# The front of a delta rule moved to the end of the turn before, its mask moved to GpSimd, its inverse levels spread over 17 steps

## The edit

The key products (`kk`) and the transposes of the keys (`k_to_rows`) of pair `i` go from steps 0 and 1 of turn `i + 1` to steps 29 and 28 of turn `i`, with the sums of squares (ScalarE, step 29), the scale (VectorE, step 30), the decayed product `AT` and `kd` (step 31) and the packing (ScalarE, step 31). The exponential of the decay goes from step 31 to step 12, and the causal mask is added by GpSimd. The silu of q goes from step 27 to 19 (through `tmp`), that of k from 28 to 26. The inverse has a table of its own: levels at steps 2, 4, 6, 8, 11 and 13 and the last two products at 15 and 16, before at 7 to 17 and at 19 and 20; the scan begins at step 20, before at 21.

```diff
+STAGE = {0: 0, 1: 1, 2: 2, 3: 3, 6: 4, 7: 5, 8: 6, 10: 8, 20: 18, 21: 19, 22: 20, 23: 21, 24: 22, 25: 23, 28: 26, 29: 27}
+LEVEL = {0: FIRST, 2: 5, 4: 7, 6: 9, 8: 11, 11: 13, 12: 14, 13: 15, 15: 16, 16: 17}
 def stage_at(k):
-    return k if k < 4 else k - 3 if k >= 19 else k - 2 if 6 <= k < 18 else FIRST if k == 5 else None
+    return STAGE.get(k)
+def level_at(k):
+    return LEVEL.get(k)
...
+            def causal(p):
+                pool.wait_ge(sem("G_in"), 32 * p + 32)
+                if p:
+                    pool.wait_ge(sem("ATc"), p)
+                    pool.wait_ge(sem("QKm"), p)
+                pool.tensor_tensor(Em[:], G[:], four(cst[:, C_CAUSAL:C_CAUSAL + P]), ALU.add).then_inc(sem("am"), 1)
...
                     decay_in(p + 1)
+                    causal(p + 1)
                     unit_blocks(p + 1)
...
-            def kk_qk(p):
-                pe.wait_ge(sem("silk"), p + 1)
-                if not isinstance(p, int) or p:
-                    pe.wait_ge(sem("on"), p)
+            def kk(p):
...
+            def qk(p):
                 pe.wait_ge(sem("silq"), p + 1)
-                pe.wait_ge(sem("am"), p + 1)
+                pe.wait_ge(sem("ATc"), p + 1)
...
             def k_to_rows(p):
+                pe.wait_ge(sem("silk"), p + 1)
...
+            def key_stage(k, i):
+                if k == 28:
+                    k_to_rows(i)
+                elif k == 29:
+                    kk(i)
...
                     cols_quarter(pos, k, k % 8, 2 * ((s + 1) % 2))
+                    key_stage(k, i)
                     if chain:
                         chain_stage(stage_at(k), i - 1, True)
+                        level_stage(level_at(k), i - 1)
                     att_stage(k - ATT_LAG, i, chain)
...
             def qk_front(k, i):
-                if k == 26:
-                    act.activation(flat(Em[:]), flat(cq[:]), ACT.Tanh, scale=0.5).then_inc(sem("tanh"), 1)
-                elif k == 27:
-                    act.activation(flat(AT[:]), flat(ck[:]), ACT.Tanh, scale=0.5).then_inc(sem("tanh"), 1)
-                elif k == 31:
+                if k == 12:
                     act.wait_ge(sem("am"), i + 1)
...
+                elif k == 18:
+                    act.activation(flat(tmp[:]), flat(cq[:]), ACT.Tanh, scale=0.5).then_inc(sem("tanh"), 1)
+                elif k == 25:
+                    act.activation(flat(AT[:]), flat(ck[:]), ACT.Tanh, scale=0.5).then_inc(sem("tanh"), 1)
+                elif k == 29:
+                    act.wait_ge(sem("k_rows"), i + 1)
...
+                elif k == 31:
+                    act.wait_ge(sem("ATc"), i + 1)
+                    for q in range(4):
+                        R = quadrant(q)
+                        r = act.activation(VU[R, 0], AT[R, :, R], ACT.Copy)
+                    r.then_inc(sem("packed"), 1)
...
             def qk_front(k, i):
-                if k in (27, 28):
+                if k in (19, 26):
...
-                elif k == 29:
-                    dve.tensor_tensor(Em[:], G[:], four(cst[:, C_CAUSAL:C_CAUSAL + P]), ALU.add).then_inc(sem("am"), 1)
+                elif k == 30:
+                    dve.wait_ge(sem("k_sum"), i + 1)
...
+                elif k == 31:
+                    dve.wait_ge(sem("KK"), i + 1)
+                    dve.wait_ge(sem("E"), i + 1)
+                    dve.wait_ge(sem("b_scale"), i + 1)
...
```

More of the change, by code:

```diff
@@ L540, in _ @@
             unit_blocks(0)
+            causal(0)
             for p in range(PAIRS):
@@ L543, in _ @@
                 if p + 1 < PAIRS:
+                    pool.wait_ge(sem("egb"), p + 1)
                     pool.wait_ge(sem("am"), p + 1)
-                    pool.wait_ge(sem("egb"), p + 1)
                     decay_in(p + 1)
+                    causal(p + 1)
                     unit_blocks(p + 1)
@@ L754, in inv_level @@
                     pe.wait_ge(sem("seed"), p + 1)
+                    pe.wait_ge(sem("beside"), p + 1)
                 if n:
@@ L848, in att_turn @@
                 if n == 1:
-                    pe.wait_ge(sem("pTE"), i + 1)
+                    pe.wait_ge(sem("p_cols"), 2 * i + 1)
                 m = sE if n == 0 else sO
@@ L852, in att_turn @@
                     tr = pe.transpose(C[:, 3, r * P:r * P + P], m[:, r, :], ident[:])
-                tr.then_inc(sem(f"pt{n}"), 1)
+                tr.then_inc(sem("p_turned"), 1)
             def att_pv(i):
-                pe.wait_ge(sem("pTO"), i + 1)
+                pe.wait_ge(sem("p_cols"), 2 * i + 2)
                 for n in range(2):
@@ L866, in chain_stage @@
                 if k == 0:
-                    kk_qk(p)
-                elif k == 1:
-                    k_to_rows(p)
+                    qk(p)
                 elif k == 2:
@@ L873, in chain_stage @@
                     q_to_rows(p)
[L874 to L879, removed]
                 elif k in (18, 21):
@@ L889, in chain_stage, with level_stage @@
                     o_to_cols(p)
+            def level_stage(k, p):
+                if k in (5, 7, 9, 11, 13, 15):
+                    inv_level(p, (k - 5) // 2)
+                elif k == 16:
+                    inv_last_y(p)
+                elif k == 17:
+                    inv_last_x(p)
+            def key_stage(k, i):
[3 more added lines that the diff above has]
+                    kk(i)
             def att_stage(k, i, chain):
@@ L935, in _ @@
                     chain_stage(stage_at(LAST_AT[n]), PAIRS - 1, False)
+                    level_stage(level_at(LAST_AT[n]), PAIRS - 1)
             for c in range(4):
@@ L1147, in qk_front @@
             def qk_front(k, i):
-                if k == 26:
-                    act.wait_ge(sem("conv0"), 2 * i + 2)
-                    act.activation(flat(Em[:]), flat(cq[:]), ACT.Tanh, scale=0.5).then_inc(sem("tanh"), 1)
-                elif k == 27:
-                    act.wait_ge(sem("conv1"), 2 * i + 2)
-                    act.activation(flat(AT[:]), flat(ck[:]), ACT.Tanh, scale=0.5).then_inc(sem("tanh"), 1)
-                elif k == 31:
+                if k == 12:
                     act.wait_ge(sem("am"), i + 1)
@@ L1160, in qk_front @@
                     r.then_inc(sem("E"), 1)
+                elif k == 18:
+                    act.wait_ge(sem("conv0"), 2 * i + 2)
+                    act.activation(flat(tmp[:]), flat(cq[:]), ACT.Tanh, scale=0.5).then_inc(sem("tanh"), 1)
+                elif k == 25:
+                    act.wait_ge(sem("conv1"), 2 * i + 2)
+                    act.activation(flat(AT[:]), flat(ck[:]), ACT.Tanh, scale=0.5).then_inc(sem("tanh"), 1)
+                elif k == 29:
+                    act.wait_ge(sem("k_rows"), i + 1)
+                    for x in range(4):
+                        r = act.activation(w[:, x // 2, x % 2, :], C[:, 2, x * P:x * P + P], ACT.Square,
+                                           accum_out=row[:, 0, x:x + 1])
+                    r.then_inc(sem("k_sum"), 1)
+                elif k == 31:
+                    if isinstance(i, int):
+                        act.wait_ge(sem("y_zero"), 1)
+                    act.wait_ge(sem("ATc"), i + 1)
[3 more added lines that the diff above has]
+                    r.then_inc(sem("packed"), 1)
+                    for q in range(0, 4, 2):
+                        r = act.activation(VU[quadrant(q), 1], AT[quadrant(q), :, quadrant(q + 1)], ACT.Copy, scale=-1.0)
+                    r.then_inc(sem("beside"), 1)
             def chain_k(k, p):
@@ L1172, in chain_k @@
                 elif k == 1:
[L1174 to L1177, removed]
                     act.wait_ge(sem("G_in"), 32 * p + 32)
@@ L1182, in chain_k @@
                     act.activation(k1[:], ck[:, :, P:T], ACT.Copy).then_inc(sem("k1"), 1)
[L1183 to L1187, removed]
-                elif k == 3:
[L1189 to L1195, removed]
+                elif k == 3:
                     act.wait_ge(sem("v_rows"), p + 1)
@@ L1220, in chain_k @@
                     act.wait_ge(sem("silz"), p + 1)
+                    if not isinstance(p, int):
+                        act.wait_ge(sem("silq"), p + 2)
                     for h in range(2):
@@ L1235, in inverse_k @@
                                    ACT.Copy).then_inc(sem("vu_out"), 1)
+                elif k == 14:
+                    act.wait_ge(sem("vu_out"), nth("vu_out", 4, p))
+                    for q in range(4):
+                        R = quadrant(q)
+                        act.activation(Um[R, :, R], VU[R, 2], ACT.Copy)
                 elif k == 15:
@@ L1264, in att_k @@
                 elif k == 13:
-                    act.wait_ge(sem("pt0"), i + 1)
-                    act.activation(pTE[:], C[:, 3, :], ACT.Copy).then_inc(sem("pTE"), 1)
+                    act.wait_ge(sem("p_turned"), 2 * i + 1)
+                    act.activation(pTE[:], C[:, 3, :], ACT.Copy).then_inc(sem("p_cols"), 1)
                 elif k == 14:
-                    act.wait_ge(sem("pt1"), i + 1)
```

(49 more changed lines are left out.)

## What the kernel has to compute

```python
    gcum = jnp.cumsum(g, axis=-1)
    decay = jnp.exp(jnp.where(causal, gcum[..., :, None] - gcum[..., None, :], -jnp.inf))
    k_beta = k * beta[..., None]
    a_mat = jnp.einsum('bnhid,bnhjd->bnhij', k_beta, k) * decay * strict
    rhs = jnp.concatenate([v * beta[..., None], k_beta * jnp.exp(gcum)[..., None]], axis=-1)
    sol = lax.linalg.triangular_solve(eye + a_mat, rhs, left_side=True, lower=True,
                                      unit_diagonal=True)
    u, w = sol[..., :dv], sol[..., dv:]
    qk = jnp.einsum('bnhid,bnhjd->bnhij', q, k) * decay
    def step(state, inp):
        q_i, k_i, u_i, w_i, qk_i, d_i = inp
        v_new = u_i - jnp.einsum('bhcd,bhde->bhce', w_i, state)
        o_i = jnp.einsum('bhcd,bhde->bhce', q_i, state) + jnp.einsum('bhij,bhje->bhie', qk_i, v_new)
        state = state * d_i[..., None, None] + jnp.einsum('bhcd,bhce->bhde', k_i, v_new)
        return state, o_i
```

## The kernel as it stood

| | |
|---|---|
| median of 3 runs | 1932.82 us (1932.26 to 1934.65) |
| the profiled execution, its own time | 1932.75 us |
| its span | 1930.9 us |
| granted TensorE clock | 0.998 |
| TensorE busy | 1908.9 us, 99% |
| VectorE busy | 1273.1 us, 66% |
| ScalarE busy | 1023.4 us, 53% |
| GpSimd busy | 49.6 us, 3% |
| DMA | 349.62 MB, mean 181 GB/s |

### One profiled run, no edit

The page is one execution under the profiler, slowest core; times in us unless marked ns, Lnnn a source line. Parts: engine busy times, 40 slices in busy tenths (PEclk is TensorE's granted clock), DMA queues, the critical chain, the costliest instruction groups (busy, mean ns, idle before and its releaser), DMA issues.

```text
span 1930.9 us, 27778 instructions
## 1 busy us (share of the span) xinstructions
PE 1908.9 (99%) x9545; PEld 1607.1 (83%) x9545; DVE 1273.1 (66%) x2261; ACT 1023.4 (53%) x2068; POOL 49.6 (3%) x80
## 2 busy tenths in 40 slices
PE   9999999999999999999999999999999999999997
PEld 7888888888888888888888788888888888888886
DVE  6658888888888756565665786555555555555555
ACT  4446665666566655455444554545444444444443
POOL 1000000000000000000000000000000000000000
PEclk9999999999999999999999999999999999999999
DMA  8666555455535557566566456555565565655552
GB/s 315 207 159 190 135 136 136 132 129 132 145 117 129 181 173 245 195 202 202 189 236 206 153 198 197 194 192 182 191 196 185 186 195 181 226 202 196 196 194 89
DMA packets 204178, 349.62 MB, mean 181 GB/s; under 512 B 6768, under 2 KB 73024, under 8 KB 203088
## 3 DMA queue, kind: packets, MB, share of 16 engines
q1 hardware_dynamic: 200704, 334.00, 52.6%
q0 software_dynamic: 3264, 14.47, 4.7%
q10 hardware_dynamic: 144, 0.26, 0.0%
HBM read 344.32 MB, written 2.10 MB: 179 GB/s over the span
## 4 chain that ended last, share of the span: by engine, by line
PE 89%; DVE 5%; issue 2%; ACT 2%; DMA 1%; DVEq 0%; ACTq 0%; POOL 0%; SPq 0%; POOLq 0%
PE dense L602 23%; PE dense L604 23%; PE dense L603 23%; PE dense L590 8%; PE dense L592 4%; PE chain L760 1%; DVE lo L1422 1%; DMA raw<-in_w_in_dram 1%; PE chain L842 1%; ACT hi L1077 1%; PE chain L1027 0%; PE chain L852 0%; PE chain L719 0%; PE chain L860 0%; DVE AT L1680 0%
## 5 line engine op out<-in xcount | busy, mean ns | idle before, releaser
L1422 DVE TENSOR_TENSOR lo<-raw,hi 128x512 fp32r<-128x512 f32 x1252 | 849.2, 690 | 518.9 <-ACT hi L1077 516.5
L1077 ACT ACTIVATE hi<-raw 128x512 fp32r<-128x512 f32 x1252 | 773.2, 630 | 620.2 <-PE dense L604 596.9
L602 PE MATMUL dense<-hi,xs 128*128 128x512 f32 x1376 | 539.7, 392 | 1.7 <-DVE xs L1970 1.1
L604 PE MATMUL dense<-lo,xs 128*128 128x512 f32 x1376 | 535.9, 389 | 0.0
L603 PE MATMUL dense<-hi,xs 128*128 128x512 f32 x1376 | 535.5, 389 | 0.0
L590 PE MATMUL dense<-xs,hi 128*128 128x512 f32 x1024 | 380.3, 410 | 1.0
L602 PEld LDWEIGHTS dense<-hi,xs 128*128 128x128 f32 x1376 | 258.4, 188 | 55.3 <-DVE xs L1970 2.0
L604 PEld LDWEIGHTS dense<-lo,xs 128*128 128x128 f32 x1376 | 258.3, 188 | 54.2
L603 PEld LDWEIGHTS dense<-hi,xs 128*128 128x128 f32 x1376 | 258.5, 188 | 52.4
L592 PE MATMUL dense<-xs,lo 128*128 128x256 f32 x1024 | 286.3, 280 | 0.0
L590 PEld LDWEIGHTS dense<-xs,hi 128*128 128x128 f32 x1024 | 192.6, 188 | 44.4 <-issue 5.2
(11 more groups left out here) (317 smaller groups left out, 1435.9 us busy)
## 6 DMA issues: line engine op xcount, KB each, us to landing
raw<-in_w_in_dram SPq DMA_DIRECT2D x115, 1024.0 KB, 5.1
raw<-in_w_ffn_gate_dram SPq DMA_DIRECT2D x44, 1024.0 KB, 5.0
raw<-in_w_ffn_up_dram SPq DMA_DIRECT2D x44, 1024.0 KB, 5.0
raw<-in_w_ffn_down_dram SPq DMA_DIRECT2D x44, 1024.0 KB, 5.0
raw<-in_w_br_att_dram SPq DMA_DIRECT2D x16, 1024.0 KB, 5.2
raw<-in_w_br_dn_dram SPq DMA_DIRECT2D x16, 1024.0 KB, 5.0
raw<-in_w_out_dram SPq DMA_DIRECT2D x16, 1024.0 KB, 5.1
raw<-in_w_ple_gate_dram SPq DMA_DIRECT2D x16, 1024.0 KB, 5.0
```

The source lines that it names most:

```text
L602: pe.matmul(o, ah, hi[:, s, :], start=(k == 0), stop=False)
L604: mm = pe.matmul(o, ah, lo[:, s, :], start=False, stop=(k == nk - 1))
L1077: act.activation(parts(pos, n)[0], raw[:, slot, off:off + 512], ACT.Copy).then_inc(sem("hi_ready"), 1)
L1422: dve.tensor_tensor(wl, raw[:, slot, off:off + 512], wh.bitcast(F32), ALU.subtract).then_inc(sem("lo_ready"), 1)
```

## Forecast, written ahead of the run

TensorE was taken to set the time, only its idle time movable: 5.1 us of named waits and perhaps 1 us of refill go, some 1.5 us come back, 4.5 us less, 1928.3 us, between 1925.8 and 1934.0.

## Measured

Slower: a run takes 1.2% more time than it did.

The changed kernel takes 1956.97 us (1953.32 to 1957.65, 4 runs) against 1932.93 us before (now the median of 4 runs): a ratio of 1.0119, 95% interval 1.0102 to 1.0137. It is 24.0 us slower; 1928.3 us had been forecast. In the profiled executions TensorE's idle time grows by 17.4 us (22.0 to 39.4) and its busy time by 6.6 us (1908.9 to 1915.5), with 9545 matmuls in both.

What follows compares the result with a forecast made beforehand.

Steps and rivals of the forecast that it cites:

- What bounds the kernel: In the delta rule's stretch TensorE sets the time with unchanged matmuls; only idle time, about 1.0 us a turn, can move.
- The waits of before: On TensorE, the key product's wait for the output multiply and the first inverse level's for its matrix go: 3.1 + 2.0 us.
- The levels: In the inverse, the level chain gets its packing 2 to 3 quarters sooner and should wait no more.
- The turn's end: In the last steps, the decayed key product comes 1 to 2 us before its reader; ScalarE no longer stands 4.65 us.
- The other side: Keys' silu and decayed product come late from VectorE; TensorE waits 1.5 us a turn, 10.5 us lost: 1938 us; slower 0.15.
- The mask: On GpSimd the causal mask may cost several us, but has ten quarters until the exponential.

## Looking back

### Why the prediction was wrong

The kernel got 24.0 us slower (1932.93 to 1956.97 us) where 4.5 us less had been forecast. The main cause is ScalarE's order: two groups of its copies were moved to places where they wait for VectorE, and all that ScalarE does for TensorE's next steps, the splits of the weights among it, stands behind them. One copy moved on by two steps gave back 14.2 us; the other group, put back after the levels, 8.6 us.

- **What bounds the kernel.** It was said that TensorE sets the time, that its work does not change, and that only about 1 us of idle time a turn can move. Right as to what sets the time, and its idle time is most of what moved: from 5.4 to 18.5 us in 360 us of the loop, 17.4 us over the span. The other 6.6 us are busy time, of which the lower clock makes at most 5.1. And 1 us a turn bounds only the gain; how much idle time a new order can add was not bounded by it.

- **The waits of before.** That the key product's 3.1 us and the first level's 2.0 us would go was right: neither shows in the profile after.

- **The levels (the step that failed).** It was said that the level chain (the steps of the inverse) has its packing 2 to 3 steps sooner and should wait no more, so the sum has no wait for it. The first level indeed waits no more, but at their new steps the copies of the last levels stand ahead of the softmax's exponentials on ScalarE, for which the prediction had no term. The copy of the rows at step 13 waits 2.26 us on ScalarE for VectorE's transpose, and the exponentials and splits behind it with it; both helpers are late to steps 15 and 16, and TensorE waits 1.5 us a turn, 10.7 us in all. Before the change the copy stood at step 17, behind the exponentials, where it waited too (10.2 us in eight times) and TensorE had no wait at the products behind it. With this copy alone moved from step 13 to 15, all else as changed, the kernel took 1942.74 us, 14.2 us less. With the last two products of the inverse alone moved two steps on, it took 1975.19 us: the wait went over to the transposes of the probabilities and grew to 22.1 us. With 1.27 us of ScalarE's work taken from step 12, it took 1955.26 us. So neither a product too close to its level nor that load on ScalarE made it, but the wait at the head of ScalarE's queue. With all the levels, the last products, the scan and the output put back to their old steps it took 1945.06 us, 11.9 us less, and the wait was gone.

- **The clock.** The prediction had no term for it. After three of the seven waits of 1.5 us TensorE's granted clock fell to 1.2 GHz for 3.4 us, at most 5.1 us in all; of four runs the one with the clock at 0.998 was 3.4 to 4.3 us faster than those at 0.995, so about 4 us of the 24.0 are the clock's. With the copy moved, or the levels put back, the clock stayed at 2.4 GHz through the loop.

- **The turn's end.** It was said that the decayed key product comes 1 to 2 us ahead of its reader on TensorE, the product with the queries. The reader does not wait, but the margin is some 0.2 us (the decayed product ends at 456.7 us, the reader starts at 456.85). VectorE, said to run back to back from 496.6 us in the kernel before, idles 0.57 us ahead of its operation at 497.34 us and is without a break only from 498.2 us; that it is late there holds. It was also said that ScalarE no longer stands 4.65 us at the turn's end. It does, for 4.1 us, now for the decayed product, and has 1.9 us of packing behind it before the split, the output gate's bias and the tanh of v. TensorE's transposes of v wait 7.9 us in all. The kernel with the levels put back (1945.06 us) kept this wait (8.0 us); with ScalarE's packing put back too, to step 3 of the next turn, and the first level matrix behind it, it took 1936.49 us and the wait was gone. In the changed kernel, VectorE's silu of v done ahead of the first level matrix changed nothing (1956.04 us; 4.3 and 3.6 us on two readers).

- **The other side.** The prediction saw a slower end at 1938 us, by the silu of the keys and the decayed product coming late at 1.5 us a turn. It named a slower VectorE beside GpSimd too, but 1932.8 - 5.1 + 10.5 makes 1938.2 with nothing in it for that. In the changed kernel the wait for the silu of the keys is 0.9 us in all, and none is for the decayed product on TensorE. It is 6.2 us in the kernel with levels and packing put back, and with two waits of 1.5 and 1.6 us beside it against the 5.1 us of old waits it comes close to that kernel's 3.9 us above the kernel before (6.2 + 1.6 + 1.5 - 5.1 = 4.2).

- **The mask.** Several us on GpSimd had been allowed; it takes 1.65 us and nobody waits for it. It makes one split of VectorE 0.93 us long instead of 0.69 us.

The sum: from 1956.97 us, 11.9 us go with the levels (about 4 of them the clock's) and 8.6 more with the packing. What is left, 3.9 us above the 1932.60 us that the kernel before took beside it, fits the wait for the silu of k at the turn's end; no run took that wait alone away. Nor was it tried to move the copy and the packing together, with the levels left at their new steps.

### What to carry to other kernels

In a kernel where each engine has a fixed program order, moving an operation earlier is no gain in itself: list for each moved one what it waits for at the new place and what stands behind it, on the engines off the critical path above all. The helper that splits or feeds the next tiles must not stand in a wait; let it do the feeding first and take the late copy a step or two later. When a reader is moved and the wait goes over to the next reader, it is the engine that is late, and not one operation.

### What the runs showed of the hardware

In the changed kernel TensorE's clock fell to 1.2 GHz behind three of seven pauses of 1.5 us; in the kernel with VectorE's order turned, which has the same seven pauses, behind one. Behind the pauses of 3.1 us, with the last products moved on, it fell in every turn with a chain. It never fell behind the 0.6 us pauses of before, the 1.2 us pauses of the kernel with the levels put back, or a single pause of 1.8 us that ends at 43 us in the kernel before. So a pause of 1.5 us puts the clock at risk and does not decide it.

GpSimd's mask can hold up VectorE. In the kernel with the packing put back, it meets VectorE's product of v:

```profile
459.53 1.79 DVE L1737 TENSOR_TENSOR bv<-bv,row 128x512 f32<-128x512 f32 x1
```

```profile
458.95 1.81 POOL L551 TENSOR_TENSOR Em<-G,cst 128x512 f32<-128x512 f32 x1 [10.37 <-DMA G<-grow]
```

1.79 us where the same product takes 0.68 us in the changed kernel, and 0.68 us in this kernel's first turn with a chain, where the mask had ended 0.5 us before. The product ends 0.56 us after the mask. In the changed kernel a split that meets the mask's end (406.26 to 407.19 us, the mask 405.05 to 406.64 us) ends 0.55 us after it. Both look as if they were held until the mask was done, though GpSimd's times are rough. The split that had begun just ahead of the mask above (458.93 us) took its usual 0.68 us. The Trainium skill, "GPSIMD Engine Reference", section "1. Specifications", says that GpSimd shares its memory interfaces with VectorE and contends with VectorE's instructions that have two inputs there; this one has two, and the trace agrees.
